# A two-layer decoder step on one core: stores of split weights move ahead in SyncE's queue, first attention scores move on TensorE, and the last square is summed on TensorE

## The chip, the cores and the metric

The kernel runs on one core of a Trainium2 chip. The metric is the device time of one execution in microseconds (us). Before the change three runs gave 1971.62, 1974.23 and 1978.95 us, median 1974.23.

## The reference, cut to what matters

Two layers of a hybrid decoder serve one prompt of 2048 tokens and 8 sample sequences of 4 tokens, with the same weights and 1024 channels.

```
layer 0: u = rmsnorm(h); xb, gate = u @ w_in_a
         xc = causal_conv4(xb); r, i = sigmoid(blockdiag(xc))
         rec = linear_scan(a(r), b(r, i, xc))
         h += (rec * silu(gate)) @ w_out_a
layer 1: u = rmsnorm(h); q, k, v, gate = u @ w_in_b
         o = sliding-window attention (128 back, sinks, ALiBi)
         h += (o * silu(gate)) @ w_out_b
after each: h += sigmoid(rmsnorm(h) @ w_ple_gate) * (p @ w_ple_proj)
end: y = rmsnorm(h); states, last keys and values are returned too
```

Everything is float32.

## The kernel before, in words

**Chunks and blocks.** The tokens go through in five chunks `g`: chunk 0 has 512 prompt tokens, chunk 1 has 384 and the 32 sample tokens (416), chunks 2 to 4 have 384 each. For each chunk TensorE walks the same list `ORDER` of 84 weight blocks `c`: X and G (layer 0's input and gate), O (its output), then the eight pairs Z, P (embedding gate and embedding projection), then k, v, q, g, o of layer 1 and its eight pairs z, p. Capital letters are layer 0, small ones layer 1. A block is 128 output channels. A big block has 8 k-tiles, and P and p, the small ones, have 2. A weight is held as a high and a low part, and so are the activations, so a k-tile takes three matmuls (line 1320): 24 for a big block and 6 for a small one.

**Weights.** The split weights lie in a ring of four buffers (`W`, `RING`), and three blocks are fetched ahead (`AHEAD`). In chunk 0 a block goes through four steps: SyncE (SP) loads it into a staging buffer (line 449 for a big block, two buffers; line 446 for a small one, one buffer); ScalarE (ACT) writes the high part into the ring (line 764), once the block that had this ring buffer has been multiplied and stored; GpSimd (POOL) writes the low part (line 593, semaphore `w_lo`); and SP stores both parts in device memory (`keep_weights`, line 455). In chunks 1 to 4 SP only loads the stored parts back (line 441). The first four of these loads wait for the stores of their ring buffer.

**SP's order.** SP works through its program in order and waits where a wait stands. In chunk 0 at block `c` it loads block `c + 3` and then stores block `c`; a load waits until the staging buffer is free:

```
if c >= STAGE:
    sp.wait_ge(w_lo.sem, w_lo.at(0, before_in_stage(c) + 1))
```

`before_in_stage` gives the block whose split must be over: for a big block among big ones the one two places earlier; for a Z or z block the Z or z two pairs (four places) earlier; for a P or p block the one in the pair before. Between them stand the loads of x for the next chunk (lines 468, 470), of p, and small tables.

**Attention.** In layer 1, behind the q blocks, TensorE works on units of 128 queries and 4 heads: 16 in chunk 0 and 12 in a later chunk. A unit has scores (line 1376, 12 matmuls), which VectorE (DVE) reads out (lines 1107 and 1109) and of which it takes the row maximum; ACT's exponentials; DVE's division (line 1121); four transposes on TensorE (line 1391); and the values (line 1408). Scores of a unit wait until DVE has read those of the unit before, transposes wait for the division. The g blocks are spread between the units. The chunk with samples (1) has one more event of its own.

**Norms.** ACT squares a tile (line 771), POOL adds it to a sum (line 602), and one product with ones on TensorE sums over partitions: `mean_square`, and `final_sum` (line 1340) for the final norm. At the very end this is followed by a square root on ACT (line 969), a reciprocal on DVE (line 1295), eight scalings and the store of y.

Of the kernel before, what the change touches and what calls it, by code (L numbers as in the profile page):

```python
# [9 lines left out]
ACT = mybir.ActivationFunctionType  # L10
# [183 lines left out]
def build(nc, A):  # L194
    ctx = ExitStack()
    with ctx:
# [233 lines left out]
        def _(sp):  # L430
# [20 lines left out]
            def keep_weights(c):  # L451

                kept, place = cached(c)
                sp.wait_ge(w_lo.sem, w_lo.at(0, c + 1))
                sp.dma_start(kept, place).then_inc(w_kept[c % RING].sem, 16)
# [59 lines left out]
            for g in range(CHUNKS):  # L515
                last = g == CHUNKS - 1
                for c in range(NBLK):
                    load_weights(g, c + AHEAD)
                    if g == 0:
                        keep_weights(c)  # L520
                    if c == 11 and g:

                        sp.wait_ge(y_fin.sem, y_fin.at(g - 1, KT))
# [62 lines left out]
        def _(pool):  # L586
# [94 lines left out]
            for g in range(CHUNKS):  # L681
                last = g == CHUNKS - 1
                for c in range(NBLK):
# [48 lines left out]
                    if kind == "q":  # L732
# [2 lines left out]
                        pool.wait_ge(q_hi.sem, q_hi.at(g, m + 1))  # L735
                        nc.gpsimd.tensor_tensor(Alo[:, m, 0:tp], Q[:, m, 0:tp], Ahi[:, m, 0:tp].bitcast(F32),
                                                ALU.subtract).then_inc(q_lo.sem, 1)
                add_square(g, "fin", KT - 1)


        @block.scalar
        def _(act):
# [30 lines left out]
            def scaled_high(g, o, k, dst, src, col):  # L773
                nc.scalar.activation(dst[:, k, 0:tokens_of(g)], src, ACT.Copy,
                                     scale=VEC[:, col:col + 1]).then_inc(hi[o].sem, 1)
# [125 lines left out]
            for g in range(CHUNKS):  # L901
                last, tp, hg = g == CHUNKS - 1, prompt_of(g), resid(g)
                for c in range(NBLK):
# [37 lines left out]
                    if kind == "P":  # L941
                        act.wait_ge(h_new["in1"].sem, h_new["in1"].at(g, m + 1))
                        square(g, "in1", m, hg[:, m, :])
                        scaled_high(g, "in1", m, Bhi, hg[:, m, :], V_G1 + m)
                    if kind == "p":
                        act.wait_ge(h_new["fin"].sem, h_new["fin"].at(g, m + 1))
                        square(g, "fin", m, hg[:, m, :])
# [353 lines left out]
        def _(pe):  # L1301
# [32 lines left out]

            def final_sum(g):

                tt = tokens_of(g)
                pe.wait_ge(added["fin"].sem, added["fin"].at(g, KT - 1))
                pe.wait_ge(proj_free.sem, proj_free.at(g, NBLK))
                nc.tensor.matmul(PSUM[:, BANK_FIN, 0:tt], ONE[:], ACC[:, 0:tt], start=True,  # L1340
                                 stop=True).then_inc(ms_done.sem, 1)

            def gate_products(g, n):

# [108 lines left out]
            def attention(g):  # L1453
                nu, fill = units_of(g), fill_of(g)
                project(g, G1, Bhi, Blo, None, 0, KT // 2)
                if seqs_of(g):
                    pe.wait_ge(q_ready.sem, q_ready.at(g, 1))
                project(g, G1, Bhi, Blo, None, KT // 2)
                if seqs_of(g):
                    sample_scores(g)  # L1460
                project(g, G1 + 1, Bhi, Blo, None, 0, KT // 2)
                pe.wait_ge(q_lo.sem, q_lo.at(g, KT))
                unit_scores(g, 0)
                project(g, G1 + 1, Bhi, Blo, None, KT // 2)
                if seqs_of(g):
                    sample_turn(g)
                unit_scores(g, 1)
                if seqs_of(g):
                    sample_values(g)
                for u in range(nu):  # L1470
                    if u + 2 < nu:
                        unit_scores(g, u + 2)
                    unit_turn(g, u)
                    if u:
                        unit_values(g, u - 1)

                    k = 2 * KT + fill * u
                    end = k + fill
                    while k < end:
                        stop = min(end, (k // KT + 1) * KT)  # L1480
                        project(g, G1 + k // KT, Bhi, Blo, None, k % KT, stop - k // KT * KT)
                        k = stop
                unit_values(g, nu - 1)
# [167 lines left out]
```

## Time and profile before

| What | Value |
|---|---|
| median of three runs | 1974.23 us |
| the profiled execution | 1975.6 us |
| its span, first to last instruction | 1973.8 us |
| mean granted TensorE clock | 0.990 |
| TensorE matmul busy | 1908.9 us, 97% |
| VectorE, ScalarE, GpSimd busy | 56%, 45%, 38% |

The busy share of TensorE says that the matmuls follow each other nearly everywhere; the busy shares of the other engines say little by themselves, since they are means over stages with different limits. A wait of another engine counts only where it makes TensorE late. A TensorE row's idle time and its releaser in brackets show that.

### The profile page before, as it was taken

To read this page: it belongs to the slowest core of one execution; us is meant where nothing else is said; L and a number is where in the kernel's file an instruction comes from. 1 tells how busy PE (TensorE), PEld (TensorE's weight loads), DVE (VectorE), ACT (ScalarE), POOL (GpSimd) and SP (SyncE) were. 2 spreads that over 40 slices of the span, in tenths; PEclk is the share of its full clock that TensorE was granted. 3 is DMA by queue.
4 is the path that set the end of the run, shared out by engine and by line. 5 is a ranking of instruction groups with operands and counts; after the bars stand their busy time and mean duration, and the time that the engine had idled before them with its cause. 6 is when DMAs were issued, how large, how long until landed. Compare 5 with 4: busy or idle time off the path is not lost.

```text
span 1973.8 us, 27560 instructions
## 1 busy us (share of the span) xinstructions
PE 1908.9 (97%) x10556; PEld 1713.5 (87%) x10556; DVE 1106.3 (56%) x1863; ACT 897.7 (45%) x1794; POOL 744.7 (38%) x631
## 2 busy tenths in 40 slices
PE   6989999999999999999999999999999999999997
PEld 4768887677889998899999879999997999999797
DVE  8975425845694417547843474694337459442834
ACT  6764434645563314435732353573225347431532
POOL 6465765876222123521211262222126222212531
PEclk9999999999999999999999999999999999999999
DMA  7657885277766673466767536776762676677255
GB/s 262 219 199 273 283 305 204 97 290 246 252 252 230 247 266 136 153 239 247 280 230 282 200 107 247 269 271 237 281 214 108 233 276 247 259 270 250 95 205 180
DMA packets 110483, 451.02 MB, mean 229 GB/s; under 512 B 14836, under 2 KB 55060, under 8 KB 66324
## 3 DMA queue, kind: packets, MB, share of 16 engines
q1 hardware_dynamic: 110352, 449.25, 63.6%
q8 instruction: 85, 1.39, 0.3%
q14 instruction: 46, 0.38, 0.1%
HBM read 362.69 MB, written 86.52 MB: 228 GB/s over the span
## 4 chain that ended last, share of the span: by engine, by line
PE 77%; DVE 13%; ACT 3%; issue 2%; DMA 2%; POOL 2%; SPq 0%; POOLq 0%; DVEq 0%; ACTq 0%
PE psum L1320 66%; DVE conv_out L1022 3%; PE psum L1408 3%; PE psum L1376 3%; PE psum L1391 2%; PE psum L1352 2%; DMA w_split<-w_cache 1%; DVE conv_out L1018 1%; DVE inv_rms L997 1%; POOL w_split L593 1%; DVE scores L1121 1%; DVE resid L1091 1%; DVE lru_or_o L1055 1%; DVE a_lo L991 1%; PE psum L1332 1%
## 5 line engine op out<-in xcount | busy, mean ns | idle before, releaser
L1320 PE MATMUL psum<-b_hi,w_split 128*128 128x384 f32 (+2 forms) x2880 | 808.6, 354 | 4.4 <-DMA w_split<-w_cache 1.9
L1320 PE MATMUL psum<-a_hi,w_split 128*128 128x384 f32 (+2 forms) x2560 | 724.2, 357 | 8.8 <-DVE a_lo L991 4.0
L1320 PEld LDWEIGHTS psum<-b_hi,w_split 128*128 128x128 f32 x2880 | 531.9, 189 | 55.8 <-issue 23.1
L1320 PEld LDWEIGHTS psum<-a_hi,w_split 128*128 128x128 f32 x2560 | 472.7, 189 | 43.9 <-issue 8.5
L1320 PE MATMUL psum<-b_lo,w_split 128*128 128x384 f32 (+2 forms) x1440 | 503.7, 350 | 0.0
L1320 PE MATMUL psum<-a_lo,w_split 128*128 128x384 f32 (+2 forms) x1280 | 447.7, 350 | 0.0
L602 POOL TENSOR_TENSOR square_sum<-square_sum,square 128x384 f32<-128x384 f32 (+2 forms) x140 | 156.0, 1114 | 424.3 <-ACT square L771 424.3
L1320 PEld LDWEIGHTS psum<-b_lo,w_split 128*128 128x128 f32 x1440 | 271.8, 189 | 11.6 <-issue 0.4
L1320 PEld LDWEIGHTS psum<-a_lo,w_split 128*128 128x128 f32 x1280 | 241.7, 189 | 18.5 <-issue 4.7
L593 POOL TENSOR_TENSOR w_split<-w_stage,w_split 128x1024 fp32r<-128x1024 f32 x68 | 167.2, 2460 | 90.0 <-ACT w_split L764 90.0
L612 POOL TENSOR_TENSOR gate_tanh<-gate_tanh,lru_or_o 128x384 f32<-128x384 f32 (+1 forms) x80 | 87.3, 1092 | 289.4 <-DVE gate_tanh L1074 283.1
L771 ACT ACTIVATE square<-resid 128x384 f32<-128x384 f32 (+2 forms) x140 | 77.3, 552 | 258.7 <-DVE resid L1235 170.4
L1064 DVE SCALAR_TENSOR_TENSOR gate_half<-psum,inv_rms 128x384 f32<-128x384 f32 (+2 forms) x120 | 70.6, 588 | 200.2 <-PE psum L1320 199.9
L1235 DVE TENSOR_TENSOR resid<-psum,resid 128x384 f32<-128x384 f32 (+2 forms) x80 | 47.3, 591 | 233.9 <-PE psum L1320 233.9
L637 POOL TENSOR_TENSOR probs_t<-probs_t,from_before_t 128x512 f32<-128x512 f32 x64 | 89.6, 1400 | 169.4 <-ACT probs_t L873 166.5
L801 ACT ACTIVATE gate_tanh<-gate_half 128x384 f32<-128x384 f32 (+2 forms) x160 | 87.8, 549 | 135.4 <-DVE gate_half L1064 134.9
L835 ACT ACTIVATE scores<-scores,row_max_neg 128x129 f32<-128x129 f32 x256 | 99.5, 397 | 32.3 <-DVE row_max_neg L1096 27.2
L1276 DVE SCALAR_TENSOR_TENSOR q<-psum,inv_rms 128x384 f32<-128x384 f32 (+2 forms) x40 | 23.6, 591 | 159.8 <-PE psum L1320 159.8
L1022 DVE SCALAR_TENSOR_TENSOR conv_out<-conv_in,vec,conv_out 128x384 f32<-128x384 f32 (+2 forms) x120 | 110.0, 916 | 4.2
L1320 PE MATMUL psum<-p_hi,w_split 128*128 128x384 f32 (+2 forms) x320 | 101.9, 359 | 0.0
L764 ACT ACTIVATE w_split<-w_stage 128x1024 fp32r<-128x1024 f32 x68 | 71.5, 1052 | 60.8 <-DMA w_stage<-w_big 60.8
L953 ACT ACTIVATE a_hi<-q 128x384 fp32r<-128x384 f32 (+1 forms) x40 | 21.8, 546 | 155.8 <-DVE q L1276 155.8
(167 smaller groups left out, 2489.7 us busy)
## 6 DMA issues: line engine op xcount, KB each, us to landing
w_split<-w_cache SPq DMA_DIRECT2D x272, 1024.0 KB, 4.9
w_cache<-w_split SPq DMA_DIRECT2D x68, 1024.0 KB, 6.9
w_stage<-w_big SPq DMA_DIRECT2D x68, 512.0 KB, 5.7
w_split<-w_cache_small SPq DMA_DIRECT2D x64, 256.0 KB, 4.4
x_stage<-x SPq DMA_DIRECT2D x32, 192.0 KB, 5.6
resid<-x SPq DMA_DIRECT2D x4, 1536.0 KB, 9.8
y_out<-resid SPq DMA_DIRECT2D x3, 1536.0 KB, 10.3
w_cache_small<-w_split SPq DMA_DIRECT2D x16, 256.0 KB, 6.3
```

Source lines behind the costliest of these rows:

```text
L593: nc.gpsimd.tensor_tensor(W[:, j % RING, 1, 0:n, :], staged(j), W[:, j % RING, 0, 0:n, :].bitcast(F32), ALU.subtract).then_inc(w_lo.sem, 1)
L602: nc.gpsimd.tensor_tensor(acc, acc, square_of(g, o, k), ALU.add).then_inc(added[o].sem, 1)
L612: ins = nc.gpsimd.tensor_tensor(tg[:, 0:tp], tg[:, 0:tp], LR[:, t % 4, 0:tp], ALU.mult)
L637: nc.gpsimd.tensor_tensor(PT[:, 1, :].rearrange("p (i q) -> p i q", i=4), PT[:, 0, :].rearrange("p (i q) -> p i q", i=4), OLD_T[:].unsquee ...
L764: nc.scalar.activation(W[:, j % RING, 0, 0:n, :], staged(j), ACT.Copy).then_inc(w_hi.sem, 1)
L771: nc.scalar.activation(acc if k == 0 else square_of(g, o, k), src, ACT.Square).then_inc(squared[o].sem, 1)
L801: nc.scalar.activation(TG[:, t % 3 if o else t % 2, 0:tt], GH[:, t % 2, 0:tt], ACT.Tanh).then_inc(tanh_done.sem, 1)
L835: ins = nc.scalar.activation(sc[:, i, 0:width + 1], sc[:, i, 0:width + 1], ACT.Exp, bias=NM[:, s, i:i + 1], accum_out=DEN[:, s, i:i + 1])
L1022: ins = v.scalar_tensor_tensor(xc, xb[:, k:k + fl], VEC[:, w:w + 1], xc, ALU.mult, ALU.add)
L1064: v.scalar_tensor_tensor(GH[:, slot, 0:tt], bank(g, c), 0.5, r[:, 0:tt], ALU.mult, ALU.mult).then_inc(proj_free.sem, 1)
L1320: ins = nc.tensor.matmul(bank(g, c), W[:, s, w, k, :], x[:, k, 0:tt], start=(k == 0 and n == 0), stop=(k == nk - 1 and n == 2))
L1376: ins = nc.tensor.matmul(PSUM[:, 4 + par, j * 2 * BLK:(j + 1) * 2 * BLK], q[h0:h0 + 64, 2 * quad + j, b * BLK:(b + 1) * BLK], keys[h0:h0 + ...
```

## The change

The stores of split weights in chunk 0 come two blocks earlier in SP's program: at block 0 those of blocks 0, 1 and 2, at block `c` that of block `c + 2`. In the chunks without samples the first unit's scores stand behind the first g block rather than in the middle of the second, the second unit's scores in the middle of it rather than behind it, and the wait for the last low part of q (`q_lo`) stands earlier with them; in the chunk with samples only that wait moves. At the end of the last chunk POOL doesn't add the last square; TensorE sums it with a second product with ones, and a small square root on ACT stands ahead of the last square.

```diff
                     load_weights(g, c + AHEAD)
                     if g == 0:
-                        keep_weights(c)
+                        if c == 0:
+                            keep_weights(0)
+                            keep_weights(1)
+                        if c + 2 < NBLK:
+                            keep_weights(c + 2)
...
-                add_square(g, "fin", KT - 1)
+                if not last:
+                    add_square(g, "fin", KT - 1)
...
+                    if kind == "p" and m == KT - 1 and last:
+                        nc.scalar.activation(NM[:, 0, 0:1], EPT[:, 0:1], ACT.Sqrt)
...
-                tt = tokens_of(g)
-                pe.wait_ge(added["fin"].sem, added["fin"].at(g, KT - 1))
-                pe.wait_ge(proj_free.sem, proj_free.at(g, NBLK))
-                nc.tensor.matmul(PSUM[:, BANK_FIN, 0:tt], ONE[:], ACC[:, 0:tt], start=True,
-                                 stop=True).then_inc(ms_done.sem, 1)
+                tt, last = tokens_of(g), g == CHUNKS - 1
+                pe.wait_ge(added["fin"].sem, added["fin"].at(g, KT - 1 - last))
+                if last:
+                    pe.wait_ge(proj_free.sem, proj_free.at(g, NBLK - 2))
+                else:
+                    pe.wait_ge(proj_free.sem, proj_free.at(g, NBLK))
+                ins = nc.tensor.matmul(PSUM[:, BANK_FIN, 0:tt], ONE[:], ACC[:, 0:tt], start=True, stop=not last)
+                if last:
+                    pe.wait_ge(squared["fin"].sem, squared["fin"].at(g, KT))
+                    ins = nc.tensor.matmul(PSUM[:, BANK_FIN, 0:tt], ONE[:], square_of(g, "fin", KT - 1),
+                                           start=False, stop=True)
+                ins.then_inc(ms_done.sem, 1)
...
+                pe.wait_ge(q_lo.sem, q_lo.at(g, KT))
                 if seqs_of(g):
                     sample_scores(g)
-                project(g, G1 + 1, Bhi, Blo, None, 0, KT // 2)
-                pe.wait_ge(q_lo.sem, q_lo.at(g, KT))
-                unit_scores(g, 0)
-                project(g, G1 + 1, Bhi, Blo, None, KT // 2)
-                if seqs_of(g):
+                    project(g, G1 + 1, Bhi, Blo, None, 0, KT // 2)
+                    unit_scores(g, 0)
+                    project(g, G1 + 1, Bhi, Blo, None, KT // 2)
                     sample_turn(g)
-                unit_scores(g, 1)
-                if seqs_of(g):
+                    unit_scores(g, 1)
                     sample_values(g)
+                else:
+                    unit_scores(g, 0)
+                    project(g, G1 + 1, Bhi, Blo, None, 0, KT // 2)
+                    unit_scores(g, 1)
+                    project(g, G1 + 1, Bhi, Blo, None, KT // 2)
```

SP's program in chunk 0, where it goes over from the O blocks to the pairs Z, P; `w_stage` is a load, `w_cache` a store, and the names with `small` are those of P. First before, from the load of P0 on:

```order
68 L446 DMA w_stage_small<-w_small 128x256 [waits w_lo_done]
69 L455 DMA w_cache<-w_split 128x2048 [waits w_lo_done]
70 L449 DMA w_stage<-w_big 128x1024 [waits w_lo_done]
71 L455 DMA w_cache<-w_split 128x2048 [waits w_lo_done]
72 L495 DMA bias_s<-bias_s 8x2x128
73 L496 DMA sinks_s<-vec 8x2x2
74 L500 DMA bias_s_new<-bias_s 8x2x4 x2
75 L446 DMA w_stage_small<-w_small 128x256 [waits w_lo_done]
76 L455 DMA w_cache<-w_split 128x2048 [waits w_lo_done]
77 L449 DMA w_stage<-w_big 128x1024 [waits w_lo_done]
78 L455 DMA w_cache_small<-w_split 256x1x256 [waits w_lo_done]
```

And the same rows of the changed kernel:

```order
68 L446 DMA w_stage_small<-w_small 128x256 [waits w_lo_done]
69 L455 DMA w_cache<-w_split 128x2048 [waits w_lo_done]
70 L449 DMA w_stage<-w_big 128x1024 [waits w_lo_done]
71 L455 DMA w_cache_small<-w_split 256x1x256 [waits w_lo_done]
72 L495 DMA bias_s<-bias_s 8x2x128
73 L496 DMA sinks_s<-vec 8x2x2
74 L500 DMA bias_s_new<-bias_s 8x2x4 x2
75 L446 DMA w_stage_small<-w_small 128x256 [waits w_lo_done]
76 L455 DMA w_cache<-w_split 128x2048 [waits w_lo_done]
77 L449 DMA w_stage<-w_big 128x1024 [waits w_lo_done]
78 L455 DMA w_cache_small<-w_split 256x1x256 [waits w_lo_done]
```

The first small store, that of P0, stood at row 78 behind the load of Z2 (row 77) and now stands at row 71, ahead of the loads of P1 and Z2. From there on each store between two loads is that of the block two places further on: row 76, between the loads of P1 and Z2, is the store of Z0 before and of Z1 now.

SP at the end of chunk 0, from the load of p7 on; `w_split<-w_cache` are the first loads of chunk 1. Before:

```order
236 L446 DMA w_stage_small<-w_small 128x256 [waits w_lo_done]
237 L455 DMA w_cache<-w_split 128x2048 [waits w_lo_done]
238 L441 DMA w_split<-w_cache 128x2048 [waits proj_done,w_kept0]
239 L455 DMA w_cache_small<-w_split 256x1x256 [waits w_lo_done]
240 L441 DMA w_split<-w_cache 128x2048 [waits proj_done,w_kept1]
241 L455 DMA w_cache<-w_split 128x2048 [waits w_lo_done]
242 L441 DMA w_split<-w_cache 128x2048 [waits proj_done,w_kept2]
243 L455 DMA w_cache_small<-w_split 256x1x256 [waits w_lo_done]
244 L441 DMA w_split<-w_cache 128x2048 [waits proj_done,w_kept3]
```

Now:

```order
236 L446 DMA w_stage_small<-w_small 128x256 [waits w_lo_done]
237 L455 DMA w_cache<-w_split 128x2048 [waits w_lo_done]
238 L441 DMA w_split<-w_cache 128x2048 [waits proj_done,w_kept0]
239 L455 DMA w_cache_small<-w_split 256x1x256 [waits w_lo_done]
240 L441 DMA w_split<-w_cache 128x2048 [waits proj_done,w_kept1]
241 L441 DMA w_split<-w_cache 128x2048 [waits proj_done,w_kept2]
242 L441 DMA w_split<-w_cache 128x2048 [waits proj_done,w_kept3]
```

Store and load alternated over four loads, each load waiting for the store just ahead of it; now row 237 is the store of z7 rather than that of z6, one store (p7) is left behind the first load, and the last two loads follow without one.

TensorE in chunk 2, where the second unit's scores end (`k_lo,a_hi` and `k_hi,a_lo` are parts of a unit's scores, `w_split` is a g block). Before:

```order
3792 L1376 MATMUL psum<-k_lo,a_hi 128x256
3793 L1376 MATMUL psum<-k_hi,a_lo 128x256
3794 L1376 MATMUL psum<-k_hi,a_hi 128x256
3795 L1376 MATMUL psum<-k_lo,a_hi 128x256
3796 L1376 MATMUL psum<-k_hi,a_lo 128x256
```

Now:

```order
3785 L1390 MATMUL psum<-k_lo,a_hi 128x256
3786 L1390 MATMUL psum<-k_hi,a_lo 128x256
3787 L1327 MATMUL psum<-b_hi,w_split 128x384
3788 L1327 MATMUL psum<-b_lo,w_split 128x384
3789 L1327 MATMUL psum<-b_hi,w_split 128x384 x2
```

Before, the third unit's scores (row 3794) followed at once on the second's; now half a g block, 12 matmuls, stands between them.

## Rows read from the trace of the kernel before

**Rows 1.** The page, busy time by engine: busy us (share) xinstructions.

```profile
PE 1908.9 (97%) x10556; PEld 1713.5 (87%) x10556; DVE 1106.3 (56%) x1863; ACT 897.7 (45%) x1794; POOL 744.7 (38%) x631
```

**Rows 2.** TensorE's waits: line <- released by: us in total, times, longest.

```profile
PE psum L1376 <- DVE scores L1109: 6.9, 4, 1.7
PE psum L1391 <- DVE scores L1121: 4.8, 10, 0.9
...
PE psum L1340 <- POOL square_sum L602: 3.0, 1, 3.0
```

**Rows 3.** Timeline of SP, chunk 0's z, p: start us, us, what it issues.

```profile
457.52 0.33 SPq L468 DMA_DIRECT2D x_stage<-x  x1
...
458.37 0.43 SPq L446 DMA_DIRECT2D w_stage_small<-w_small  x1
...
471.95 0.43 SPq L455 DMA_DIRECT2D w_cache<-w_split  x1
472.42 0.43 SPq L449 DMA_DIRECT2D w_stage<-w_big  x1
```

**Rows 4.** Line 449, issue to landing: 186 to 219, 459 to 489, 340 to 400 us.

```profile
DMA to landing us min/median/max: 5.8/6.0/6.9
...
DMA to landing us min/median/max: 5.8/6.4/6.8
...
DMA to landing us min/median/max: 4.3/4.4/4.5
```

**Rows 5.** Timeline, weight splits of chunk 0: start us, us, instruction, idle before, releaser.

```profile
195.10 2.67 POOL L593 TENSOR_TENSOR w_split<-w_stage,w_split 128x1024 fp32r<-128x1024 f32 x1 [8.91 <-ACT w_split L764]
...
448.54 1.18 POOL L593 TENSOR_TENSOR w_split<-w_stage_small,w_split 128x256 fp32r<-128x256 f32 x1
458.63 2.38 POOL L593 TENSOR_TENSOR w_split<-w_stage,w_split 128x1024 fp32r<-128x1024 f32 x1 [8.91 <-ACT w_split L764]
...
470.96 1.06 ACT L764 ACTIVATE w_split<-w_stage 128x1024 fp32r<-128x1024 f32 x1 [1.97 <-DMA w_stage<-w_big]
...
494.15 2.40 POOL L593 TENSOR_TENSOR w_split<-w_stage,w_split 128x1024 fp32r<-128x1024 f32 x1 [0.87 <-ACT w_split L764]
```

**Rows 6.** The chain that ended last, 190 to 300 us: start, us, what.

```profile
197.82 50.61 PE psum L1320 x222
```

**Rows 7.** Timeline of TensorE, first blocks of chunk 1.

```profile
510.32 0.45 PE L1320 MATMUL psum<-a_hi,w_split 128*128 128x416 f32 x1 [1.41 <-DMA w_split<-w_cache]
...
518.05 0.43 PE L1320 MATMUL psum<-a_hi,w_split 128*128 128x416 f32 x1 [2.10 <-issue]
```

**Rows 8.** Timeline of TensorE and VectorE, first units of chunk 2's attention.

```profile
1119.72 0.39 PE L1376 MATMUL psum<-k_hi,a_hi 64*128 64x256 f32 x2 [1.72 <-DVE scores L1109]
...
1121.26 1.11 PE L1391 MATMUL psum<-identity,scores 128*128 128x128 f32 x4 [0.56 <-DVE scores L1121]
...
1120.52 0.69 DVE L1121 TENSOR_TENSOR scores<-scores,row_sum 128x512 f32<-128x512 f32 x1
```

**Rows 9.** Stretches behind those waits, chunks 2 to 4: busy us; the clock behind POOL.

```profile
1122.00:1126.00 4.00, 4.00 (x24) 3.75 (x23) 2.91 (x7) 2.34 (x10) 1.88 (x2) 0.69 0.00 0
...
1475.00:1480.00 5.00, 5.00 (x40) 3.94 (x39) 4.38 (x14) 2.55 (x12) 1.89 (x2) 1.00 0.01 3
...
1828.00:1832.00 4.00, 4.00 (x23) 3.55 (x21) 2.13 (x5) 1.87 (x9) 1.88 (x2) 0.62 0.01 2
```

**Rows 10.** Timeline of POOL, last low part of q in chunk 0.

```profile
310.84 1.29 POOL L736 TENSOR_TENSOR a_lo<-q,a_hi 128x512 fp32r<-128x512 f32 x1
```

**Rows 11.** Timeline, end of the program: the last square's way to the root.

```profile
1961.30 0.99 POOL L602 TENSOR_TENSOR square_sum<-square_sum,square 128x384 f32<-128x384 f32 x1 [4.18 <-ACT square L771]
1962.35 0.91 PE L1340 MATMUL psum<-square_sum,ones 128*128 128x384 f32 x2 [2.97 <-POOL square_sum L602]
1963.30 0.58 ACT L969 ACTIVATE inv_rms<-psum,eps 128x384 f32<-128x384 f32 x1 [0.77 <-PE psum L1340]
```

**Rows 12.** Timeline of ACT, an early weight split in chunk 0.

```profile
37.11 1.06 ACT L764 ACTIVATE w_split<-w_stage 128x1024 fp32r<-128x1024 f32 x1 [4.79 <-DMA w_stage<-w_big]
```

## Prediction

> **What bounds the kernel now.** I first read the page's busy times: TensorE's matmuls cover 97% of the span, the next engine 56% [rows 1]. So a saving elsewhere is worth only what it takes from TensorE's few waits, and a new wait ahead of TensorE counts in full. Second, the list of TensorE's waits by releaser: the largest that the change touches are the first scores of attention (6.9 us in four times), the transposes behind them and the last sum (3.0 us) [rows 2]. The reader is to see how little there is to win. Third, since the change moves stores in SP's queue, the timelines of SP, ACT and POOL in chunk 0, where each weight block is loaded, split and stored, and last the timeline of TensorE at the places that the change names.
>
> The sum is made against the profiled execution, 1975.6 us (span 1973.8 and 1.8 around it), which lies 1.4 us over the median of 1974.2.
>
> **Stores two blocks earlier.** SP holds everything behind a waiting command. The trace shows it: the small load at 458.37 us goes out directly behind an x load that waited until 457.52 [rows 3], although the split of the small block before it, all that this load needs, had ended at 449.7, 448.54 plus 1.18 [rows 5]. Before, the store of block c stood at place c and its split was long over, so it held up nothing. Now the store of c + 2 waits for the split of c + 2, and directly behind it stands the load of c + 4. Two kinds of stretch differ.
>
> Where all blocks are big, the load of c + 4 needs the staging buffer of c + 2, so it waited for the same split already. It loses one issue, 0.47 us, from 471.95 to 472.42 [rows 3], and lies behind a 1 MB store. I take nothing for it, because these splits are ready well ahead of TensorE.
>
> In the pairs Z, P (and z, p) the load of the next Z needed only the split of the Z two pairs back. Now it goes out after the split of the Z just ahead of it. That closes a loop: split over, store issued 0.47, load lands L, ACT's high part 1.06, hand-over 0.08 (470.96 + 1.06 to 472.10, the POOL row behind it), POOL's low part 2.40 [rows 5], split over. Without L that is 4.01 us. TensorE needs for a pair 24 + 6 = 30 matmuls at 50.61 / 222 = 0.228 us [rows 6], 6.84 us. It doesn't matter that TensorE has three blocks in its ring: one turn of the loop brings one pair, so the slower of the two sets the pace once the lead is used up, and at Z2 and z2 it is used up before (POOL ends Z2's low part at 197.77 and TensorE goes on at 197.82 [rows 5, 6]).
>
> L: loads that go out directly behind a store land after 5.8 to 6.9 us, median 6.0 and 6.4 in the two stretches; loads ahead of their store take 4.4 [rows 4]. I take 5.8, the least of the first kind, because in a longer loop the same bytes have more time. A turn is then 9.81 us.
> - Layer 0: from Z2's split there are six turns, Z3 to Z7 and k0: 6 x (9.81 - 6.84) = +17.8.
> - Layer 1: z2's low part ends at 458.63 + 2.38 = 461.01, z7's at 494.15 + 2.40 = 496.55 [rows 5]. These five turns take 35.54 now and 5 x 9.81 = 49.05 then: +13.5.
>
> Together +31.3. With L at 4.4 a turn is 8.41 and the two are 9.4 + 6.5 = +15.9; with 6.9 it is 10.91 and they are 24.4 + 19.0 = +43.4.
>
> A rule speaks for the lower end. The Trainium skill, "DMA: Bandwidth & Descriptors", section "Queues, rings and completion order", says that completions aren't first in, first out for an issuing engine, so a load need not wait for the store ahead of it. Taken at its widest, L would be that of a load with no store ahead; the rows on landing speak against that here.
>
> **Three smaller costs in chunk 0.** At the start three stores now go out together, ahead of the load of block 4. ACT already waits 4.79 us for block 5's load before the split at 37.11 [rows 12], and its first gate activations stand behind that split. I take +1.3, an estimate within 0 and that wait of 4.8. Behind k0 and behind z7 TensorE starts after a wait, and after such a wait the granted clock can fall (0.69 and 0.62 for 4 us in chunks 2 and 4, 1.00 in chunk 3 [rows 9]): 4 x 0.31 = 1.24 or 4 x 0.38 = 1.52 us each time; I take one such drop, +1.5, with 0 and 5 as ends (three drops and some). Inside the loop a drop is hidden: 6.84 + 1.5 is still under 9.81.
>
> **First loads of chunk 1.** Before, store and load alternated and each load waited for the store ahead of it; TensorE waited 1.41 and 2.10 us [rows 7]. Now all stores but p7's are out. Next in line is the landing of the first of these loads, which goes out behind z7's store just before TensorE wants it. I take -3.0 of the 3.51, with 0 as the other end.
>
> **Attention's first scores.** In chunks 2 to 4 TensorE waits 1.72 us for DVE's read-out before the third unit's scores and 0.56 for the division before the first transposes [rows 8]. With 12 matmuls between the second and the third unit's scores the read-out is over in time. The transposes still wait some tenths, since the division stands on DVE behind the second unit's read-out. I take 2.0 of the 2.28 per chunk, 6.0 in three. In chunk 0 the last low part of q comes late from POOL, at 310.84 + 1.29 = 312.13 [rows 10], and TensorE will be waiting for it; I take 1.0 there. If the idle time goes, so do the slow matmuls behind it in chunks 2 and 4: 1.24 + 1.52 = 2.8. Together -9.8; the ends are -5 (the 6.9 of [rows 2] with a new wait of 0.5 in each chunk) and -11.9 (4 x 2.28 + 2.8). The chunk with samples keeps its order, and the earlier wait there finds q long split.
>
> **Last square.** POOL's add (0.99) and its hand-overs drop out between the square and TensorE [rows 11]; the first product with ones runs early, the second takes its place. The table that ACT loaded for the root was already hidden behind the add. It now comes ahead of the last square and may delay that by some tenths, so I take -0.75 of 1.0, with 0 as the other end. POOL has nothing behind the add.
>
> **Sum.** 31.3 + 1.3 + 1.5 - 3.0 - 9.8 - 0.75 = +20.6; 1975.6 + 20.6 = 1996.2, less 1.4 for the median: 1995.
>
> **Rivals.**
> - *The loads overtake the stores.* L is 4.4: 15.9 in place of 31.3, +5.2, and the time 1979. For it: the rule above, and loads of 4.4 us in this trace. Against it: all ten loads behind a store took 5.8 or more. 0.09.
> - *Faster: the loop doesn't bind.* The place is again SP's store of a Z; the mechanism is that the next load is in time, because it lands sooner than any here or because the wait holds the store alone. The other terms make -10.75, so it decides from 11 turns of (76.58 + 10.75) / 11 = 7.94 us downwards (76.58 is what TensorE and the old splits take for them, 41.04 + 35.54), that is L under 3.9. If no turn is late and no cost in chunk 0 comes: -3.5 - 9.8 - 0.75, time 1960. For it: TensorE's work ahead of each Z is three blocks long. Against it: the least landing is 4.3, and SP's order as told above. 0.09.
> - *The slow clock stays.* TensorE waits in each of the eleven turns. If it runs them at half clock, a pair takes 13.7 us, which is over the loop: 11 x 13.7 - 76.6 = +74, time about 2037. The Trainium skill, "TensorE: Matmul & The Clock Gate", section "HAM oscillation", tells of a loop in which the wait for a transfer throttles TensorE anew each time. Against it: the waits then vanish, and behind the waits of attention the clock was back after 4 us. 0.04.
>
> **How the numbers follow.** The forecast has 0.78 and its own range 1984 to 2007: 0.7 us in L is 7.7 us in eleven turns, and attention and the small costs give the rest. The range for 8 in 10 takes in the first rival downwards and L at 6.9 upwards: 1976 to 2008. A difference of 0.5%, 9.9 us, is about what a measurement of this kernel can tell from no change. Slower by more than that: the forecast and the slow clock, 0.82. Within it: the first rival, 0.09. Faster: 0.09.
>
> **What would show it.** In the profile after: in chunk 0's pairs the load of a Z goes out right behind the end of the split before it, ACT waits longer for it, and TensorE waits about 3 us for POOL's low part ahead of each Z from Z3 and z3 on, ten to eleven times, with splits about 9.8 us apart. The two waits at the start of chunk 1 and the 1.72 us before the third scores are gone. I am wrong if the splits of Z follow at 7 us, or if TensorE's waits for POOL's splits stay at a few us in all.

## The result and the profile after

The changed kernel takes 2007.2 us (median of four runs, 2006.21 to 2008.0) beside 1976.05 for the kernel before, measured with it: ratio 1.0153, 95% interval 1.0137 to 1.0169. That is +31.2 where the working gave +20.6. Its profiled execution took 2006.92 us with a span of 2005.1. One of the ten executions of pairs_bias below took 10637.93 us, the other nine 1970.88 to 1978.07, and its ratio leaves that one out.

Busy times and TensorE's waits (line <- released by: us in total, times, longest) of the kernel after, against [rows 1, 2]:

```profile
PE 1922.2 (96%) x10558; PEld 1718.0 (86%) x10558; DVE 1109.5 (55%) x1863; ACT 896.2 (45%) x1795; POOL 746.1 (37%) x630
```

```profile
PE psum L1327 <- POOL w_split L597: 24.4, 12, 3.4
...
PE psum L1390 <- POOL a_lo L740: 9.5, 1, 9.5
...
PE psum L1353 <- ACT square L776: 1.4, 1, 1.4
```

The kernel before has this row for the weight splits, and none for a low part of q:

```profile
PE psum L1320 <- POOL w_split L593: 2.7, 3, 1.1
```

TensorE now waits for weight splits in twelve places rather than three, and in one place 9.5 us for a low part of q. The waits of the scores and of the last sum of [rows 2] (6.9 and 3.0) are gone; the last sum now waits 1.4 for the square itself.

**The loop of the pairs.** SP, ACT, POOL and TensorE of the kernel after over one turn of chunk 0's z, p (start us, us, instruction, idle before and releaser), against [rows 3, 5]:

```profile
503.29 0.33 SPq L455 DMA_DIRECT2D w_cache<-w_split  x1
503.66 0.43 SPq L449 DMA_DIRECT2D w_stage<-w_big  x1
...
509.55 1.06 ACT L769 ACTIVATE w_split<-w_stage 128x1024 fp32r<-128x1024 f32 x1 [6.25 <-DMA w_stage<-w_big]
...
510.69 2.38 POOL L597 TENSOR_TENSOR w_split<-w_stage,w_split 128x1024 fp32r<-128x1024 f32 x1 [4.90 <-ACT w_split L769]
...
513.10 0.33 SPq L455 DMA_DIRECT2D w_cache<-w_split  x1
513.47 0.43 SPq L449 DMA_DIRECT2D w_stage<-w_big  x1
```

TensorE at the first blocks of turns, from Z2 to k0 in layer 0 and from z2 to z7 in layer 1:

```profile
200.78 0.50 PE L1327 MATMUL psum<-a_hi,w_split 128*128 128x512 f32 x1 [0.94 <-POOL w_split L597]
...
260.42 0.69 PE L1327 MATMUL psum<-b_hi,w_split 128*128 128x512 f32 x1 [3.11 <-POOL w_split L597]
...
493.57 0.50 PE L1327 MATMUL psum<-b_hi,w_split 128*128 128x512 f32 x1 [0.56 <-POOL w_split L597]
503.32 0.79 PE L1327 MATMUL psum<-b_hi,w_split 128*128 128x512 f32 x1 [2.64 <-POOL w_split L597]
513.13 0.50 PE L1327 MATMUL psum<-b_hi,w_split 128*128 128x512 f32 x1 [1.32 <-POOL w_split L597]
522.72 0.50 PE L1327 MATMUL psum<-b_hi,w_split 128*128 128x512 f32 x1 [2.49 <-POOL w_split L597]
...
542.02 0.50 PE L1327 MATMUL psum<-b_hi,w_split 128*128 128x512 f32 x1 [2.53 <-POOL w_split L597]
```

The split ends at 513.07 (510.69 plus 2.38), the store goes out at 513.10, the next load at 513.47, and TensorE starts the block at 513.13, 9.81 us after the one of the turn before. From z2 to z7 a turn takes (542.02 - 493.57) / 5 = 9.69 us, from Z2 to k0 (260.42 - 200.78) / 6 = 9.94.

The landing of line 449 in the two stretches (186 to 243 and 490 to 545 us), against [rows 4]:

```profile
DMA to landing us min/median/max: 5.8/5.8/6.6
...
DMA to landing us min/median/max: 5.7/5.8/5.9
```

No load behind a store lands in the 4.4 us of the loads ahead of their store. Nor do the loads take longer than those of [rows 4] behind a store: what is new is when a load goes out, not how long it takes. The large stores of the second stretch land sooner than the loads that go out 0.37 us behind them (name, count, size, median us to landing):

```profile
w_cache<-w_split SPq DMA_DIRECT2D x6, 1024.0 KB, 4.8
```

The Trainium skill, "DMA: Bandwidth & Descriptors", section "Queues, rings and completion order", says that completions aren't first in, first out for an issuing engine, so a load might have landed ahead of its store. In these rows none did: 0.37 + 5.8 is more than 4.8.

**Where the time went.** This table is read from TensorE's timeline: a stage is the time from its first matmul to the first of the next (the last stage's to the end of the span). The columns to the right are the experiments. "Attention" has the g blocks in it.

| us | before | after | stores_only | scores_only | rest_only | one_ahead | pool_stores | pairs_old_place |
|---|---|---|---|---|---|---|---|---|
| X, G (chunk 0) | 128.7 | 131.3 | 131.1 | 128.5 | 129.7 | 129.3 | 133.7 | 131.6 |
| Z, P | 56.6 | 75.7 | 75.3 | 56.7 | 56.6 | 57.4 | 56.7 | 56.7 |
| k, v | 22.7 | 24.6 | 24.6 | 22.7 | 22.7 | 23.8 | 23.5 | 22.7 |
| attention (chunk 0) | 96.0 | 103.9 | 104.0 | 93.0 | 94.6 | 95.7 | 104.2 | 101.4 |
| z, p | 57.9 | 72.8 | 72.2 | 58.1 | 58.0 | 56.6 | 57.3 | 57.9 |
| X, G (chunk 1) | 92.1 | 88.3 | 88.3 | 91.6 | 91.4 | 88.2 | 88.2 | 93.5 |
| attention, chunks 2, 3, 4 | 70.3, 68.9, 70.4 | 66.8 each | 70.4, 70.1, 68.8 | 66.8 each | 66.8 each | 66.8 each | 66.8 each | 66.8 each |
| last z, p, to the end | 56.9 | 56.3 | 57.0 | 57.9 | 56.3 | 56.3 | 56.6 | 56.3 |

After less before: Z, P +19.1, z, p +14.9, k, v +1.9, start +2.6, attention of chunk 0 +7.9, first blocks of chunk 1 -3.8, attention of chunks 2 to 4 -9.2, end -0.6. What is left of +31.3 in the span, some -1.5, lies in stages that the table doesn't list.

**The part that was not foreseen.** TensorE and POOL of the kernel after at chunk 0's first scores, against [rows 10]:

```profile
340.99 2.34 POOL L597 TENSOR_TENSOR w_split<-w_stage,w_split 128x1024 fp32r<-128x1024 f32 x1 [4.57 <-ACT w_split L769]
343.29 1.26 POOL L740 TENSOR_TENSOR a_lo<-q,a_hi 128x512 fp32r<-128x512 f32 x1
```

```profile
344.60 0.59 PE L1390 MATMUL psum<-k_hi,a_hi 64*128 64x256 f32 x2 [9.48 <-POOL a_lo L740]
```

The last low part of q is short, but in POOL's program it stands behind a weight split, and this split waited for a late load. SP's rows say why the load was late:

```profile
330.67 0.33 SPq L455 DMA_DIRECT2D w_cache<-w_split  x1
331.04 0.67 SPq L495 DMA_DIRECT2D bias_s<-bias_s  x1
331.75 1.39 SPq L496 DMA_DIRECT2D sinks_s<-vec  x1
333.19 1.40 SPq L500 DMA_DIRECT2D bias_s_new<-bias_s  x2
334.63 0.45 SPq L449 DMA_DIRECT2D w_stage<-w_big  x1
```

Store and load wait for the same split (over at 330.65, 328.25 plus 2.40 on POOL), and in every fourth block four small loads stand between them: 334.63 - 330.67 = 3.96 us, not one issue. Not all of it is lost, for this load then lands after 5.2 us (others behind small loads after 3.5, 3.6 and 5.2), and one directly behind a store takes 5.7 or more. With the stores at their old place (rest_only) the same small loads stand behind a store that is long free, and run while SP has to wait anyway:

```profile
296.15 0.45 SPq L455 DMA_DIRECT2D w_cache<-w_split  x1
296.65 0.67 SPq L495 DMA_DIRECT2D bias_s<-bias_s  x1
297.36 1.05 SPq L496 DMA_DIRECT2D sinks_s<-vec  x1
298.46 2.15 SPq L500 DMA_DIRECT2D bias_s_new<-bias_s  x2
301.75 0.34 SPq L449 DMA_DIRECT2D w_stage<-w_big  x1
```

**The gains and the clock.** First blocks of chunk 1, against [rows 7]; first third-unit scores and first transposes of chunk 2, against [rows 8]; the end, against [rows 11]:

```profile
549.92 0.46 PE L1327 MATMUL psum<-a_hi,w_split 128*128 128x416 f32 x1 [0.81 <-DMA w_split<-w_cache]
...
1161.89 0.39 PE L1390 MATMUL psum<-k_hi,a_hi 64*128 64x256 f32 x2
...
1162.92 0.66 PE L1405 MATMUL psum<-identity,scores 128*128 128x128 f32 x4
...
1993.69 0.91 PE L1353 MATMUL psum<-square,ones 128*128 128x384 f32 x2 [1.44 <-ACT square L776]
```

Of 3.51 us at chunk 1's start 0.81 is left, and neither scores nor transposes wait in chunk 2. The granted clock (the column behind POOL) behind the scores of chunk 2 is 1.00, where it was 0.69 [rows 9]; in the pairs of the kernel after it falls in some turns to its lower level, 1.2 GHz, for part of the stretch, and behind k0's wait too:

```profile
1160.00:1166.00 6.00, 5.95 (x46) 5.25 (x46) 5.74 (x16) 3.39 (x17) 1.63 (x2) 1.00 0.48 168
...
503.00:507.00 4.00, 3.68 (x10) 2.97 (x11) 2.17 (x3) 0.30 (x1) 2.79 (x3) 0.58 0.78 250
513.00:517.00 4.00, 3.87 (x17) 3.22 (x18) 2.19 (x3) 0.09 (x1) 3.86 (x4) 1.00 0.82 264
522.00:526.00 4.00, 3.28 (x9) 2.61 (x10) 3.22 (x3) 1.07 (x3) 4.00 (x4) 0.67 0.67 229
...
260.00:264.00 4.00, 3.58 (x9) 2.82 (x10) 3.18 (x3) 1.58 (x2) 4.00 (x3) 0.57 0.75 250
```

Behind k0 it costs 4 x 0.43 = 1.7 us (k, v: +1.9). Inside the loop it costs nothing: the turn with 0.58 (503.32 to 513.13, 9.81 us) is hardly longer than the next one with 1.00 (513.13 to 522.72, 9.59 us).

### The profile page after: what moved, and what is told of

Read it like the earlier page. It is cut to its first block, busy times and chain, and to the rows that moved or that the text cites. A ratio compares the mean times of both kernels' runs of the same rounds, so it can differ in the third digit from the quotient of the medians.

```text
span 2005.1 us, 27562 instructions
## 1 busy us (share of the span) xinstructions
PE 1922.2 (96%) x10558; PEld 1718.0 (86%) x10558; DVE 1109.5 (55%) x1863; ACT 896.2 (45%) x1795; POOL 746.1 (37%) x630
## 4 chain that ended last, share of the span: by engine, by line
PE 68%; DVE 12%; POOL 7%; issue 4%; ACT 4%; DMA 4%; SPq 1%; DVEq 0%; POOLq 0%; ACTq 0%
PE psum L1327 58%; POOL w_split L597 4%; DMA w_stage<-w_big 3%; PE psum L1422 3%; DVE conv_out L1029 3%; PE psum L1390 3%; PE psum L1405 2%; PE psum L1366 2%; POOL square_sum L606 1%; DVE inv_rms L1004 1%; DVE lru_or_o L1062 1%; DVE conv_out L1025 1%; POOL square_sum_in L606 1%; ACT w_split L769 1%; DVE resid L1098 1%
## 5 line engine op out<-in xcount | busy, mean ns | idle before, releaser
L840 ACT ACTIVATE scores<-scores,row_max_neg 128x129 f32<-128x129 f32 x256 | 99.5, 396 | 29.7 <-DVE row_max_neg L1103 24.6
L740 POOL TENSOR_TENSOR a_lo<-q,a_hi 128x384 fp32r<-128x384 f32 (+1 forms) x40 | 42.7, 1068 | 120.9 <-ACT a_hi L960 120.9
```

The source lines that it names most:

```text
L840: ins = nc.scalar.activation(sc[:, i, 0:width + 1], sc[:, i, 0:width + 1], ACT.Exp, bias=NM[:, s, i:i + 1], accum_out=DEN[:, s, i:i + 1])
```

## The experiments

A ratio is that of a kernel to the kernel before, measured with it, with its 95% interval. Theory A says that the stores two ahead cost their time by the closed loop of split, store, load and split.

**stores_only**: the kernel before with the stores of the change.

```diff
-                        keep_weights(c)
+                        if c == 0:
+                            keep_weights(0)
+                            keep_weights(1)
+                        if c + 2 < NBLK:
+                            keep_weights(c + 2)
```

> Before plus the stores two blocks earlier, nothing else. Theory A (SP holds the next load of a Z behind the store of the Z ahead, so split, store, load and split form a loop of 9.8 us against TensorE's 6.84): Z, P of chunk 0 takes 75 to 76 us and z, p 72 to 73, as in the changed kernel, and the late splits also make attention of chunk 0 wait for the last low part of q, 6 to 7 us at the old place of the scores; the first loads of chunk 1 give 3.8 back. Time about 2016, 40 us over before. Rival B (the new place of the scores is what costs chunk 0's attention its 8 us): that stage stays at 96 us and the time is about 2009.

Measured: 2018.52 us, 1.0207 (1.0179 to 1.0234), +42.4. All of the loss, and some more, is the stores'; chunk 0's attention is 104.0 us with the old order of scores too, so the new order isn't what costs there, and rival B falls. TensorE waits 5.8 us for q's low part at the old place of the scores, a little under the 6 to 7 expected. Its waits for splits are much as in the kernel after:

```profile
PE psum L1324 <- POOL w_split L597: 26.0, 13, 2.9
```

**rest_only**: the kernel after with the store at its old place (the same lines the other way round).

> The changed kernel with the stores back at their old place: new place of the scores and last square on TensorE. Theory A: attention of chunks 2 to 4 at 66.8 us as in the changed kernel, chunk 0's 1 to 3 us under 96, last stage 0.6 less; time about 1965, 11 us under before. Rival B: chunk 0's attention loses about 8 us here too, time about 1974.

Measured: 1966.26 us, 0.9954 (0.9939 to 0.9970), -9.8. With stores_only that makes +32.6, beside +31.2 of both together: the parts add up.

**scores_only**: the kernel before with `attention` as changed, and nothing else.

> The kernel before with the new order of attention's first scores alone; stores and last square as before. If the gains of the change are the scores' (attention of chunks 2 to 4 at 66.8 us in place of 70.3, 68.9 and 70.4, clock included) and the last square's (0.6) apart from each other: 1966.5 to 1968.5 us, and chunk 0's attention 94 to 96. If part of the gain of the version with both came from elsewhere: above 1970.

Measured: 1965.97 us, 0.9943 (0.9925 to 0.9960), a little under the range, and chunk 0's attention at 93.0, 3.0 under before, also below it. The intervals of scores_only and rest_only overlap: the gain is the scores', and the last square's 0.6 us is seen in the table alone, not in the times.

**one_ahead**: the kernel after with the store of `c + 1` in step `c`.

```diff
                             keep_weights(0)
-                            keep_weights(1)
-                        if c + 2 < NBLK:
-                            keep_weights(c + 2)
+                        if c + 1 < NBLK:
+                            keep_weights(c + 1)
```

> The changed kernel with the store of block c + 1 in place of c + 2 at block c. Theory A: the load of a Z then stands behind the store of the P before it and no longer behind the store of the Z, so the loop is open: Z, P near 57 and z, p near 58 us, no long wait for q, and the first loads of chunk 1 still don't wait for their stores. Time about 1962. Rival C (early stores cost by sharing the DMA engines with the loads, not by the order on SP): the stores are still a block earlier than before, so about half of the loss stays: about 1985.

Measured: 1964.05 us, 0.9937 (0.9913 to 0.9961), 2 us over the expected time; rival C falls. In step c of a Z the store is then that of the P, so that no load of a Z stands behind the split of the Z just before it; the pairs take 57.4 and 56.6, and chunk 1 starts in 88.2. The loop is a matter of one place in the queue.

**pool_stores**: the kernel after, each store issued by GpSimd right behind its split, none by SP.

```diff
+                pool.wait_ge(w_lo.sem, w_lo.at(0, j + 1))
+                nc.gpsimd.dma_start(kept, place).then_inc(w_kept[j % RING].sem, 16)
```

> The changed kernel with the 84 stores issued by GpSimd's own queue right behind each split, none by SP. They go out as early as in the changed kernel, but SP waits for none. Theory A: no turns of 9.8 us ahead of each Z; what GpSimd needs to issue a store (about 1 us each, an estimate from nothing in these traces) is paid in chunk 0's pairs, 0 to 2 us per pair; time 1960 to 1985. Rival C (sharing the DMA engines): the loads land no earlier than in the changed kernel and the pairs stay near 75 and 73 us; time 1995 to 2010.

Measured: 1977.29 us, 1.001 (0.9998 to 1.0022). The store goes out as early as in the kernel after, with the same bytes, and the pairs take 56.7 and 57.3: it is not the early traffic but SP's wait that makes the loop. (Here the stores have left SP's queue as well; one_ahead, where they stay in it, takes away the wait alone.) What is won there is lost elsewhere, since POOL now pays for each store:

```profile
64.38 2.41 POOL L591 TENSOR_TENSOR w_split<-w_stage,w_split 128x1024 fp32r<-128x1024 f32 x1
67.09 0.60 POOL L595 DMA_DIRECT2D w_cache<-w_split  x1 [0.30 <-POOL w_split L591]
67.71 1.31 POOL L624 TENSOR_TENSOR b_lo<-gate_tanh,b_hi 128x512 fp32r<-128x512 f32 x1
```

0.30 + 0.60 us stand between a split and the low part that TensorE needs next; X and G take 133.7 us, the O blocks 47.8 (44.2 before), and the scores of chunk 0 wait 5.3 us for q's low part.

**three_ahead**: the kernel after with the store of `c + 3`, ahead of the load of `c + 4`, so that a load of any big block goes out behind the split just before it. One run.

```diff
-                        if c + 2 < NBLK:
-                            keep_weights(c + 2)
+                        for j in range(0 if c == 0 else c + 3, min(c + 3, NBLK - 1) + 1):
+                            keep_weights(j)
```

> The changed kernel with the store of block c + 3 in step c, ahead of the load of c + 4: each load now goes out only behind the split of the block just before it, for big blocks too. Theory A (what costs is the closed loop of split, store issue, load and split): every big block of chunk 0 takes 9 to 10 us of its own, so that chunk 0's stages of big blocks only (LRU, O, q, g, o) go up as well: 0.6 x its former time or more on top, and the kernel takes 2120 to 2280 us. Theory E (the store's bytes compete with the load, the order doesn't matter): the same bytes in the same time, so 1990 to 2030.

Measured: 2251.31 us. The loop now binds among big blocks. Two splits of the q stage, and TensorE's waits:

```profile
433.37 2.34 POOL L594 TENSOR_TENSOR w_split<-w_stage,w_split 128x1024 fp32r<-128x1024 f32 x1 [8.56 <-ACT w_split L766]
442.97 2.36 POOL L594 TENSOR_TENSOR w_split<-w_stage,w_split 128x1024 fp32r<-128x1024 f32 x1 [7.26 <-ACT w_split L766]
```

```profile
PE psum L1324 <- POOL w_split L594: 126.7, 32, 7.3
```

The splits are 9.60 us apart, and the eight q blocks take 79.3 us, 9.9 each (44.5 before, 5.6 each). The bytes are the same, so theory E falls, and a turn of 9.6 to 9.9 us is measured where the kernel had none. Theory A's time came out, but not its share for each stage: the O blocks grew by 0.84 of their time (81.1 for 44.2 us) and q by 0.78, X and G (154.8), chunk 0's attention (123.7) and the o blocks (63.4 for 43.7) by 0.20 to 0.45, under the 0.6 expected.

**pairs_old_place**: the kernel after with the old place of the stores in the pairs alone.

```diff
+                        pairs = Z0 <= c + 2 < L1 or c + 2 >= Z1
+                        for j in range(stored[0], min(c if pairs else c + 2, NBLK - 1) + 1):
+                            keep_weights(j)
+                            stored[0] = j + 1
```

> The changed kernel, except that in the pairs Z, P and z, p the stores stand at their old place (that of block c in step c); everywhere else they stay two blocks ahead. Theory A (the loop of split, store and load in the pairs is what costs, and the late scores of chunk 0 follow from it): the two loops of pairs go back to 57 to 59 us each, chunk 0's attention to 95 to 101, and the time is 1964 to 1973 us. Theory E (stores two ahead cost in every stage, by their traffic or by SP's queue, and the pairs only show it): the pairs stay above 62 and the time above 1980.

Measured: 1976.21 us, 0.9992 (0.9982 to 1.0002), outside A's range. The pairs are back at 56.7 and 57.9, as A says. But chunk 0's attention is 101.4, and the wait for q's low part is still there:

```profile
PE psum L1391 <- POOL a_lo L741: 7.2, 1, 7.2
```

So most of this wait does not come from the pairs. The theory that the late scores are an after-effect of the loop fell here: 7.2 of the 9.5 us are made among the big blocks.

**q_first**: the kernel after, but in POOL's program the last low part of q stands ahead of that weight split.

```diff
+                    q_first = kind == "q" and m == KT - 1
+                    sum_first = sum_first or q_first
...
-                    if sum_first:
+                    if sum_first and not q_first:
                         split_low(g, c + AHEAD)
...
+                    if q_first:
+                        split_low(g, c + AHEAD)
```

> The changed kernel, except that POOL makes the last low part of q ahead of the weight split that stood before it in its queue. Theory A (the late weight splits hold up POOL, and q's low part stands behind one of them): TensorE's wait of 9.5 us before chunk 0's first scores goes or falls under 3 us, chunk 0's attention goes from 103.9 us to 94 to 97, the pairs stay at 75.7 and 72.8, and the time is 1998 to 2001 us. Theory D (the new order of the scores is what costs chunk 0, since it asks for q earlier): the wait stays at over 6 us and the time at 2006 to 2008.

Measured: 2000.54 us, 1.0116 (1.0101 to 1.0131). The wait falls from 9.5 to 2.1 us and chunk 0's attention to 96.0: the queue on POOL is what carried the late load to TensorE.

```profile
PE psum L1394 <- POOL a_lo L742: 2.1, 1, 2.1
```

**bias_first**: the kernel after, but the four small loads stand ahead of the store in SP's program. This and the next were to tell what made the load late.

```diff
                     load_weights(g, c + AHEAD)
+                    if g == 0 and c % 4 == 3 and c // 4 < 4 * NKV:
+                        load_bias(c // 4 // NKV, c // 4 % NKV)
...
-                    if g == 0 and c % 4 == 3 and c // 4 < 4 * NKV:
-                        load_bias(c // 4 // NKV, c // 4 % NKV)
```

> The changed kernel, except that in every fourth step of chunk 0 the four small loads of bias and sinks stand ahead of the store of block c + 2 in SP's queue, not between it and the next weight load. Theory G (behind the store's wait these small loads delay the next weight load by 3.6 to 4 us each time, and that makes q's low part late): TensorE's wait for it falls from 9.5 us to under 4, chunk 0's attention from 103.9 to 95 to 99, the pairs stay at 75.7 and 72.8, the time is 1998 to 2003 us. Theory H (the weight load lands later because it shares the queues with the store, whatever stands between): the wait stays above 7 and the time at 2004 to 2008.

Measured: 2004.73 us, 1.0134 (1.0119 to 1.0149). The time lies in H's range, the wait, from 9.5 to 5.0, between the two, and chunk 0's attention, from 103.9 to 99.7, just above G's.

**pairs_bias**: both edits, those of pairs_old_place and of bias_first.

> Stores at their old place in the pairs, two blocks ahead elsewhere, as pairs_old_place (1976 us, chunk 0's attention 101.4), and the small loads of bias and sinks ahead of the store. Theory G: the wait for q's low part falls from 7.2 us to under 3, chunk 0's attention to 94 to 97, the time to 1967 to 1972. Theory H: attention 99 to 102 and 1974 to 1977 us.

Measured: 1974.72 us (1973.85 without the long execution), 0.9985 (0.9972 to 0.9997): the time and chunk 0's attention, 99.1, are at the lower end of H's ranges; the wait goes from 7.2 to 4.0, over G's 3. The waits of these two runs, and of rest_only:

```profile
PE psum L1390 <- POOL a_lo L740: 5.0, 1, 5.0
```

```profile
PE psum L1391 <- POOL a_lo L741: 4.0, 1, 4.0
```

```profile
PE psum L1386 <- POOL a_lo L736: 0.7, 1, 0.7
```

Neither theory holds alone. Taken as differences between single profiles, the small loads make 9.5 - 5.0 = 4.5 and 7.2 - 4.0 = 3.2 us of the wait, the loop in the pairs 9.5 - 7.2 = 2.3 and 5.0 - 4.0 = 1.0, and 4.0 less the 0.7 of rest_only is left; that it is the store directly ahead of each load is argued, not shown. For it speaks the landing of line 449 between 255 and 315 us, in pairs_bias and in rest_only:

```profile
DMA to landing us min/median/max: 5.7/6.2/6.6
```

```profile
DMA to landing us min/median/max: 4.2/5.6/6.7
```

0.6 us more at the median, and one issue more (0.37), in a stage where each such turn feeds the next. How much is the one and how much the other was not told apart.

**late_one_q**: the rest of the change, stores at their old place up to layer 1's first z (`Z1`) and one ahead from there on, with q's low part as in q_first.

```diff
+                        keep_weights(c) if c <= Z1 else None
+                        if Z1 <= c < NBLK - 1:
+                            keep_weights(c + 1)
```

> The rest of the change (scores behind the first gate block, last square summed by TensorE), with the stores at their old place up to Z, P and one block ahead from there on, and POOL making q's last low part ahead of the weight split. Theory A: nothing in chunk 0 is slower than before, chunk 1's first loads are found in time, and the time is 1958 to 1964 us, 0.6 to 0.9 per cent under before. Theory F (what one kernel saves in chunk 0 is given back in the next stage, since TensorE then meets the same loads): 1964 to 1968, as the versions without it.

Measured: 1960.18 us, 0.9914 (0.9899 to 0.9929), the fastest, and its interval lies below that of rest_only; it overlaps that of one_ahead. Chunk 0's attention takes 92.3 us and chunk 1's X, G 88.2: no wait for q's low part, and the first loads find their blocks stored.

## Why the prediction was right, and the step that failed

The time lies 12 us above the forecast, and 0.8 under the upper end of the range. In the pairs the mechanism is the one forecast; the largest miss, in chunk 0's attention, is a cost that the working had put at nothing. That the time lies inside the range all the same is in part luck: the upper end was made for loads that land after 6.9 us (+12 in the two loops), they landed after 5.8, and what filled that room was the other cost. The terms:

- **The loop in the pairs** (+17.8 and +13.5): +19.1 and +14.9. A turn of 9.81 was the working's; it measured 9.94 in layer 0, where one load took 6.6 to land, and 9.69 in layer 1. That SP's place is the cause is shown by one_ahead and pool_stores, and the length of a turn, apart from the pairs, by three_ahead.
- **Big blocks** (nothing): this is the step that failed. "It loses one issue, 0.47 us ... I take nothing for it, because these splits are ready well ahead of TensorE." Two things are wrong in it. In every fourth block the load loses not one issue but the four small loads as well, 3.96 us of issue here. And TensorE isn't the only one that a late split reaches: on POOL q's low part is queued behind it. The working knew that TensorE would be waiting for this low part [rows 10], but priced the wait as in the kernel before. It measured 9.5 us; q_first, which changes POOL's order alone, takes 7.4 of it away, bias_first 4.5, pairs_old_place 2.3 (the three overlap).
- **Chunk 0's attention** (-1.0, inside the attention term): +7.9. The wait of 9.5 us and the low clock behind it (0.50 over 344 to 348 us, some 2 us), less the 3.0 that scores_only gains there, make 8.5. That is 8.9 us off the forecast, the largest part of the 10.6 by which the sum (+20.6 for +31.2) was short; the loops make 2.7 of it and the start 1.3, and first loads and the stages beyond give some back.

The row behind "0.50 over 344 to 348":

```profile
344.00:348.00 4.00, 3.40 (x16) 2.85 (x17) 1.65 (x6) 0.05 (x1) 0.93 (x4) 0.50 0.96 311
```

- **Start** (+1.3): +2.6, inside its bounds of 0 and 4.8. The size is rough: with the same program there, q_first has 128.6 in X, G and then 47.9 in O, together 3.6 over before. ACT waits 7.71 us ahead of a split at 36.53, where it waited 4.79 at [rows 12]:

```profile
36.53 1.06 ACT L769 ACTIVATE w_split<-w_stage 128x1024 fp32r<-128x1024 f32 x1 [7.71 <-DMA w_stage<-w_big]
```

- **One clock drop** (+1.5): one, behind k0, 1.7; none behind z7.
- **First loads of chunk 1** (-3.0): -3.8. **Attention of chunks 2 to 4** (-8.8 with the clock): -9.2, for the reason given; the transposes wait no tenths, as was thought, but not at all. **Last square** (-0.75): -0.6 in the table.
- **The rivals.** The loads did not overtake (no landing under 5.7 in the pairs). The loop bound. The slow clock came in some turns (0.58, 0.67) and not in others (1.00), and each time for part of a turn, so that the work still fits into the loop. TensorE's waits for the splits came as often as forecast but were 2 us each on average (24.4 in twelve), not about 3. The Trainium skill, "TensorE: Matmul & The Clock Gate", section "HAM oscillation", tells of a loop where the low clock comes back at every wait and is paid every time. In these rows it came back in some turns, and no turn was longer for it.

What stays open: the 3.3 us of q's wait that neither the pairs nor the small loads explain (above), and what makes X and G late. It isn't the small loads (131.1 in bias_first), nor two stores at the start (129.3 in one_ahead, 129.7 in rest_only).

## What to carry to other kernels

A command that waits in a queue holds all that is behind it: before a wait is moved forward, list every instruction that the next wanted one now stands behind, with its period (each fourth block here), and compare it with what stood there while the engine had to wait anyway. Then follow the late result along each engine's program to the first consumer, since here a late split cost little itself but had a short instruction queued behind it that TensorE needed. An earlier store was worth 3.8 us in one place (chunk 1's start), and one block ahead, only where it helps, kept it without the loop.

## What the runs showed of the hardware

A large store issued by GpSimd cost that engine 0.60 us in the row above (0.57 to 0.73 over the 68 of pool_stores) and a wait of 0.30 for the result that it had just written itself, where SP spent 0.33 to 0.45 (rows above); a queue that is free of waits isn't free of cost. And the granted clock differed from one turn of ten microseconds to the next (0.58, 1.00 and 0.67 in the stretches of 4 us from 503, 513 and 522 us, each behind a wait of TensorE of 1.3 to 2.6 us), while the turns of the loop, paced by the load, stayed at 9.59 to 9.81 us.
